# A down product in Strassen's form at the end of a fused mixer and ConvFFN layer

## What was changed

Down takes pairs of inner blocks and pairs of row blocks, and so 2 x 2 blocks of the activations, [128 x 128] each, against 2 x 2 blocks of the weights, [128 x 512] each, in seven products instead of eight. The four sums of activation blocks are made by VectorE in gate/up and stored beside the blocks, seven to a pair (`act_b`, a "unit" is its half for two row pairs); the four sums of weight blocks are made by VectorE in down. The ninth row block stays in the plain form (`rest`). A pair of inner blocks meets two of the four row pairs at step k and the other two at step k+1; the sums of PSUM banks are kept across the two pairs of a step, so that most products add two pairs before VectorE takes them over (`VISITS`, `product_order`). Four additions to `x` per visit take the place of two per row block. In gate/up the last tap of the convolution moves from VectorE to ScalarE (`tap_last`), and the buffers of split weight units go from 12 to 10. New loads, waits and memory places follow from this; the core of the diff:

```diff
         def store(t):
             f, p = divmod(t, 2)
...
             sp.wait_ge(a_ready, 2 * (t + 1))
...
-              .then_inc(a_stored[t % 2], 16)
-
...
-            sp.wait_ge(half.unit_split, 7 * NF - 2)
+            if f % 2 == 0:
+                sp.dma_start(act_b[i, p][:, 0, :], kept[p][:, 0:2 * P]).then_inc(first_stored[p].sem, 16)
+                if p == 0:
+                    sp.dma_start(act_r[i][:, 0, :], kept[p][:, 4 * P:5 * P]).then_inc(first_stored[p].sem, 16)
+            else:
+                sp.dma_start(act_b[i, p][:, 1:3, :], gc[p][:, 0:4 * P].rearrange("p (k n) -> p k n", k=2))\
+                  .then_inc(second_stored[p].sem, 16)
+                if p == 0:
+                    sp.dma_start(act_r[i][:, 1, :], gc[p][:, 4 * P:5 * P]).then_inc(second_stored[p].sem, 16)
+
+        def store_sums(t):
+            f, p = divmod(t, 2)
+            i = f // 2
+            sp.wait_ge(sums_done, f + p)
+            sp.dma_start(act_b[i, p][:, 3:5, :], kept[p][:, 0:4 * P].rearrange("p (k n) -> p k n", k=2))\
+              .then_inc(sums_stored[p].sem, 16)
+            sp.dma_start(act_b[i, p][:, 5:7, :], ends[:, :, :]).then_inc(sums_stored[p].sem, 16)
...
+        def down_head():
+            sp.wait_ge(half.unit_split, 7 * NF)
             sp.wait_ge(half.plus_step, 4 * NF)
-            Done.stored(sp, 0)
-            tiles.load_a(sp, 0)
             tiles.load_w(sp, 0)
-            Done.stored(sp, 1)
-            tiles.load_a(sp, 1)
...
+            Done.blocks(sp, 0, 1)
+            tiles.load_unit(sp, 0)
...
+        def tap_last(t):
+            f, p = divmod(t, 2)
+            out = gc[p][:, 0:2 * NP2[p]]
+            scale, bias = taps[:, f, 2:3], taps[:, f, 3:4]
...
+            n = 2 * NP2[p] if p == 0 else PROMPT - ROW0[p]
+            u = act.activation(out[:, 0:n], gp[:, ROW0[p] + 2:ROW0[p] + 2 + n], ACT.Identity, bias=bias, scale=scale)
+            if p:
+                u = act.activation(streams(out[:, n:]), gs[:, :, 2:2 + LB], ACT.Identity, bias=bias, scale=scale)
+            u.then_inc(tapped.sem, 1)
 
...
-            for src, dst in parts:
-                ins = dve.tensor_scalar(dst, src(2), tap[2], tap[3], ALU.mult, ALU.add)
-            chain.link(ins)
+            tapped.wait(dve, t + 1)
...
+            f, p = divmod(t, 2)
...
-            dve.tensor_tensor(second, bank_a(t)[:, 0:n], second, ALU.mult).then_inc(a_ready, 1)
+            if f and f % 2 == 0:
+                sums_stored[p].wait(dve, 32 * (f // 2))
+            dve.tensor_tensor(to[:, 0:n], up1[p][:, 0:n], first, ALU.mult).then_inc(a_ready, 1)
+            dve.tensor_tensor(to[:, n:2 * n], bank_a(t)[:, 0:n], second, ALU.mult).then_inc(a_ready, 1)
+
+        order = Count(dve, sum_step)
+
+        def sums(t):
+            f, p = divmod(t, 2)
+            i = f // 2
+            a11, a21 = kept[p][:, 0:2 * P], kept[p][:, 2 * P:4 * P]
+            a12, a22 = gc[p][:, 0:2 * P], gc[p][:, 2 * P:4 * P]
+            dve.wait_ge(a_ready, 2 * (t + 1))
+            first_stored[p].wait(dve, PER_PAIR[p] * (i + 1))
+            if p or i:
+                sums_stored[1 - p].wait(dve, 32 * (i + p))
+            order.link(dve.tensor_tensor(ends[:, 0, :], a21, a22, ALU.add))
+            order.link(dve.tensor_tensor(a21, a11, a21, ALU.subtract))
+            order.link(dve.tensor_tensor(a11, ends[:, 0, :], a11, ALU.subtract))
+            dve.tensor_tensor(ends[:, 1, :], a12, a11, ALU.subtract).then_inc(sums_done, 1)
 
         half.lo(dve, (0, 2))
         half.lo(dve, (0, 3))
...
-            if t == QUADS - 1:
-                tiles.rows_low(dve, 1)
-            elif t:
+            if t and (t - 1) // 2 % 2:
+                sums(t - 1)
+            if t and t + 1 < QUADS:
                 take_up1(t + 1)
-                if t == QUADS - 2:
-                    tiles.rows_low(dve, 0)
+            if t == QUADS - 2:
...
 
 
-DOWN_CHUNKS = [[0, 1], [2, 3], [4, 5]] + [[f + i for i in range(4)] for f in range(6, NF, 4)]
-DOWN_BANKS = (7, 3, 5, 4, 2, 0, 6, 1)
+VISITS = [(k, q) for k in range(PAIRS + 1) for q in ((2, 3) if k % 2 == 0 else (0, 1))]
+pairs_at = lambda k: [i for i in (k - 1, k) if 0 <= i < PAIRS]
+UNITS = [(i, k % 2 == 0) for k in range(PAIRS + 1) for i in pairs_at(k)]
+units_at = lambda k: [UNITS.index((i, k % 2 == 0)) for i in pairs_at(k)]
+RESTS = [[0]] + [[i, i + 1] for i in range(1, PAIRS, 2)]
+
+PRODUCTS = {1: (0, 0), 2: (1, 2), 3: (6, 3), 4: (2, 7), 5: (5, 4), 6: (3, 6), 7: (4, 5)}
+W_NEED = (0, 4, 2, 6, 3, 5, 7, 1)
+W_FIRST = (0, 2, 1, 3, 4, 6, 5, 7)
...
+def product_order():
+
+    order = [("rest", 0, 0), ("rest", 0, 1)]
+    for v, (k, _) in enumerate(VISITS):
+        order.append(("p", v, 1))
+        order += [("p", v - 1, 7)] if v else []
+        order += [("p", v, 5), ("p", v, 2)]
+        order += [("p", v - 1, 4)] if v else []
+        order += [("p", v, 6), ("p", v, 3)]
+        if v % 2 and k % 2 == 0 and 0 < k < PAIRS - 1:
+            order += [("rest", k // 2, side) for side in range(2)]
+    n = len(VISITS) - 1
+    return order + [("rest", len(RESTS) - 1, 0), ("p", n, 7), ("p", n, 4), ("rest", len(RESTS) - 1, 1)]
+
+
...
 class DownTiles:
 
...
+    def load_unit(self, sp, n):
+        i, p = UNITS[n]
+        if n >= 4:
+            sp.wait_ge(self.made, unit_done(n - 4))
+        sp.dma_start(self.mem_raw[f"u{n % 4}_lo"][:, :, :], self.act_b[i, int(p)]).then_inc(self.u_in[n % 4].sem, 16)
+
...
+    def weight_sum(self, dve, i, step):
+
+        raw = self.mem_raw[f"w{i % 3}_lo"]
+        if step == 0:
+            self.w_in[i % 3].wait(dve, 32 * (i // 3 + 1))
+            if i >= 3:
+                dve.wait_ge(self.made, pair_done(i - 3, True))
+            u = dve.tensor_tensor(raw[:, 4:6, :], raw[:, 1:4:2, :], raw[:, 0:2, :], ALU.subtract)
+        elif step == 1:
+            self.w_sum.wait(dve, 3 * i + 1)
+            u = dve.tensor_tensor(raw[:, 6, :], raw[:, 3, :], raw[:, 4, :], ALU.subtract)
+        else:
+            self.w_sum.wait(dve, 3 * i + 2)
+            u = dve.tensor_tensor(raw[:, 7, :], raw[:, 2, :], raw[:, 6, :], ALU.subtract)
+        u.then_inc(self.w_sum.sem, 1)
+
...
+    def weights_low(self, pool, i, n):
+        x = (W_NEED if i else W_FIRST)[n]
+        hi, lo = self.weights(i)
+        self.w_hi.wait(pool, 5 * i + W_GROUP[x] + 1)
+        self.w_sum.wait(pool, 3 * i + W_SUMS[x])
+        pool.tensor_tensor(lo[:, x, :], self.mem_raw[f"w{i % 3}_lo"][:, x, :], hi[:, x, :].bitcast(F32), ALU.subtract)\
+            .then_inc(self.w_split.sem, 1)
...
+    def unit_low(self, dve, n, half):
+        hi, lo = self.unit(n)
+        rows = slice(half * P, (half + 1) * P)
+        self.u_hi.wait(dve, n + 1)
+        dve.tensor_tensor(lo[:, :, rows], self.mem_raw[f"u{n % 4}_lo"][:, :, rows], hi[:, :, rows].bitcast(F32), ALU.subtract)\
+           .then_inc(self.u_split.sem, 1)
+
...
+        def product(v, n):
+            k, q = VISITS[v]
+            slot, form = PRODUCTS[n]
+            b = base[v % 2] + {2: 0, 5: 2, 3: 2}.get(n, 1)
+            half = q % 2
+            if n == 1:
+                if v == 0:
+                    for i in SETS[0]:
+                        done.bank_free(pe, i)
+                elif v == 1:
+                    done.bank_free(pe, SETS[1][0])
+                    added.wait(pe, summed_at[("rest", 0, 1)])
+                else:
+                    added.wait(pe, summed_at[("s", v - 2, 4)])
+                for u in units_at(k):
+                    tiles.u_split.wait(pe, LOWS.index((u, half)) + 1)
+            elif n in (6, 3):
+                added.wait(pe, summed_at[("s", v, 1)])
+            elif n == 7:
+                added.wait(pe, summed_at[("s", v, 3)])
+            elif n == 4:
+                added.wait(pe, summed_at[("s", v, 2)])
+            rows = slice(half * P, (half + 1) * P)
+            pairs = list(zip(pairs_at(k), units_at(k)))
+            for at, (i, u) in enumerate(pairs):
+                if i == k and half == 0 or k == 0 and half == 0:
+                    tiles.w_split.wait(pe, tiles.weight_at(i, form))
+                mm = mm3g(pe, ps[:, b, :], [y[:, slot, rows] for y in tiles.unit(u)], [y[:, form, :] for y in tiles.weights(i)],
+                          n in (1, 2, 5) and at == 0, at == len(pairs) - 1)
+            mm.then_inc(made, 1)
+
+        def rest(m, side):
+            if m == 0:
+                done.bank_free(pe, REST_SETS[0][side])
+            elif m == 1:
+                done.bank_free(pe, REST_SETS[1][side])
+            else:
+                added.wait(pe, summed_at[("rest", m - 1, side)])
+            for i in RESTS[m]:
+                if side == 0:
+                    tiles.r_split.wait(pe, i + 1)
+                for f in range(2):
+                    form = 2 * f + side
+                    tiles.w_split.wait(pe, tiles.weight_at(i, form))
+                    mm = mm3g(pe, rest_bank(m, side), [y[:, f, :] for y in tiles.rest(i)], [y[:, form, :] for y in tiles.weights(i)],
```

(170 more changed lines are left out.)

351 lines of the change are left out of this document (229 added, 122 removed).

## The program it belongs to

```python
def _conv_ffn(h, conv_st, w_g, w_u, conv_w, conv_b, w_d):
    g = h @ w_g                                  # [1152, 1024] @ [1024, 2816]
    u = h @ w_u
    gp = jnp.concatenate([conv_st.astype(g.dtype), g], axis=1)
    gc = conv_b + sum(conv_w[j] * gp[:, j:j + L] for j in range(FFN_CONV))
    y = (jax.nn.gelu(gc) * u) @ w_d              # [1152, 2816] @ [2816, 1024]
    return y, gp[:, -(FFN_CONV - 1):]
x = x + y
y = _rmsnorm(x, norm_f)
```

## The kernel as it stood

| | |
|---|---|
| time, median of 3 runs | 1403.08 us (1401.65 to 1404.45) |
| span of the profiled execution | 1400.4 us |
| TensorE matmul busy | 1363.7 us (97%) |
| VectorE busy | 776.8 us (55%) |
| ScalarE busy | 471.4 us (34%) |
| GpSimd busy | 520.4 us (37%) |
| TensorE in the chain that ended last | 92% |
| from 575 to 1104 us, gate/up: TensorE / VectorE busy | 519.0 / 368.5 us of 529 |
| from 1112 to 1388 us, down: TensorE / VectorE busy | 276.0 / 128.7 us of 276 |

### Its profile

One profiled execution on the slowest core, in us unless ns is written; L12 is line 12 of the kernel. 1 busy time (PEld: TensorE's weight loads), 2 busy tenths in 40 slices (PEclk: granted clock), 3 DMA queues, 4 the chain that ended last, 5 costly groups with the idle time before them and its releaser, 6 DMA issues.

```text
span 1400.4 us, 23237 instructions
## 1 busy us (share of the span) xinstructions
PE 1363.7 (97%) x9267; PEld 1236.0 (88%) x9267; DVE 776.8 (55%) x1401; ACT 471.4 (34%) x970; POOL 520.4 (37%) x496
## 2 busy tenths in 40 slices
PE   7999999999999999988999999999999999999997
PEld 6988888889998788878999999999999888888886
DVE  4444131457642455798666666666666576333435
ACT  6341242234332144664333333333333351120212
POOL 5130342457642344543444434344443261120200
PEclk9999999999999999999999999999999999999999
DMA  6222632244336765221212222121212671130203
GB/s 246 70 81 83 214 116 82 88 164 153 111 102 233 263 210 177 71 85 57 85 58 85 74 70 88 63 86 57 85 68 74 226 283 64 64 128 26 103 15 120
DMA packets 81754, 158.56 MB, mean 113 GB/s; under 512 B 6967, under 2 KB 42579, under 8 KB 81135
## 3 DMA queue, kind: packets, MB, share of 16 engines
q1 hardware_dynamic: 81503, 157.01, 32.4%
q10 hardware_dynamic: 144, 0.07, 0.0%
HBM read 110.71 MB, written 46.34 MB: 112 GB/s over the span
## 4 chain that ended last, share of the span: by engine, by line
PE 92%; DVE 3%; DMA 1%; ACT 1%; issue 1%; POOL 1%; SPq 0%; DVEq 0%; ACTq 0%; POOLq 0%
PE bank L93 17%; PE bank L95 17%; PE bank L94 17%; PE bank L110 11%; PE bank L112 11%; PE bank L111 11%; PE bank L2033 1%; PE bank L1225 1%; PE bank L1282 1%; PE bank L1300 1%; PE bank L1986 1%; DMA m_t_in<-scratch_pT 1%; PE bank L2016 1%; PE bank L2045 0%; PE bank L2015 0%
## 5 line engine op out<-in xcount | busy, mean ns | idle before, releaser
L307 POOL TENSOR_TENSOR w_lo<-w_raw,w_hi 128x512 fp32r<-128x512 f32 x75 | 109.1, 1468 | 165.4 <-ACT w_hi L302 165.4
L2747 DVE TENSOR_TENSOR d_x<-bank,d_x 128x512 f32<-128x512 f32 x126 | 85.2, 688 | 136.9 <-PE bank L95 136.8
L930 POOL TENSOR_TENSOR w_lo<-w_raw,w_hi 128x1024 fp32r<-128x1024 f32 x33 | 79.0, 2408 | 134.4 <-ACT w_hi L1007 134.4
L110 PE MATMUL bank<-f_t_hi,w_hi 128*128 128x256 f32 (+1 forms) x412 | 121.4, 295 | 4.4 <-ACT f_u L2322 2.5
L111 PE MATMUL bank<-f_t_lo,w_hi 128*128 128x256 f32 (+1 forms) x412 | 121.1, 294 | 0.0
L112 PE MATMUL bank<-f_t_hi,w_lo 128*128 128x256 f32 (+1 forms) x412 | 121.0, 294 | 0.0
L93 PE MATMUL bank<-w_hi,p_h1T_hi 128*128 128x512 f32 x288 | 114.0, 396 | 0.9 <-POOL w_lo L930 0.9
L93 PE MATMUL bank<-w_hi,d_a_hi 128*128 128x512 f32 x288 | 113.8, 395 | 0.0
L94 PE MATMUL bank<-w_lo,d_a_hi 128*128 128x512 f32 x288 | 113.7, 395 | 0.0
L95 PE MATMUL bank<-w_hi,d_a_lo 128*128 128x512 f32 x288 | 113.6, 395 | 0.0
L94 PE MATMUL bank<-w_lo,p_h1T_hi 128*128 128x512 f32 x288 | 113.0, 392 | 0.0
(11 more groups left out here) (323 smaller groups left out, 3659.7 us busy)
## 6 DMA issues: line engine op xcount, KB each, us to landing
w_raw<-in_w SPq DMA_DIRECT2D x81, 512.0 KB, 4.5
e_a_lo<-scratch_act SPq DMA_DIRECT2D x22, 576.0 KB, 6.9
scratch_pN<-p_n_out SPq DMA_DIRECT2D x36, 256.0 KB, 2.1
c_lo<-in_w SPq DMA_DIRECT2D x16, 512.0 KB, 6.5
scratch_act<-c_hi SPq DMA_DIRECT2D x22, 320.0 KB, 2.1
scratch_pT<-p_t_out SPq DMA_DIRECT2D x36, 192.0 KB, 1.9
scratch_act<-c_lo SPq DMA_DIRECT2D x22, 256.0 KB, 2.0
p_arena<-in_x SPq DMA_DIRECT2D x9, 512.0 KB, 6.0
```

The source lines that it names most:

```text
L110: pe.matmul(out, stat[0], mov[0], start=start, stop=False, skip_group_check=True)
L307: pool.tensor_tensor(lo, self.unit_source(n), hi.bitcast(F32), ALU.subtract).then_inc(self.unit_split, 1)
L930: pool.tensor_tensor(w_lo[:, i % NS_, :], raw[:, i % 2, :], w_hi[:, i % NS_, :].bitcast(F32), ALU.subtract).then_inc(g["piece_split"], 1)
L2747: dve.tensor_tensor(x, bank[DOWN_BANKS[n % 8]], x, ALU.add).then_inc(added.sem, 1)
```

## Timing with the edit

Run time went up by 0.85%.

The changed kernel takes 1.0085 times the time of the kernel before (95% interval 1.0067 to 1.0102), about 1415 us for 1403.2. Three of its four executions took 1413.3 to 1418.2 us; the fourth was disturbed (1900 us) and is left out. Forecast was 1381. The profiled execution has a span of 1411.5 us, 11.1 more than before.

What follows compares the result with a forecast made beforehand. Down was taken to be bound by TensorE: 1403.1 - 30.7 (matmuls gone) + 3 (stalls) + 2 (gate/up and handover) + 4 (end) = 1381.4 us, range 1373 to 1392.

Steps and rivals of the forecast that it cites:

- The work that goes: Down, bound by TensorE: 1056 matmuls instead of 1188, the 132 that go all on the path, 30.7 us less.
- Stalls in the steps: Down's eleven steps: VectorE's 18.5 to 22 us fit beside 22.4 us of TensorE with little slack; plus 3 us.
- Gate/up and the handover: VectorE hardly busier in gate/up; ScalarE's tap adds a hop, unit, sums and splits must be ready at once; plus 2 us.
- The end: Last two short visits of down: VectorE's adds and final scaling exceed TensorE's time; plus 4 us.
- The other side: VectorE behind in every step, 3 us in each of eleven, 0.3 us in each of 22 quads: about 1416 us; slower 0.04.

Runs made afterwards that it cites:

- the reordered kernel: Changed kernel, all work kept, handover reordered: last two quads' row sums on GpSimd, second pair's weights loaded and summed earlier, ninth row block after third product; 0.9953, 1397.7 us.

## Review

### Why the prediction was wrong

The prediction was 1381 us, the measured time about 1415. The main cause: at the handover from gate/up into down VectorE had 23.2 us of instructions and waits to get through before the first addition to `x`, and TensorE, which could run 4.9 us of matmuls without that addition, stood still for 14.9 us. With the same work in another order around the handover the kernel took 1397.7 us.

- **The work that goes.** 132 fewer matmuls at 0.233 us were to give 30.7 us. That held where down is steady: two steps take 45.1 us, and 192 matmuls alone are 44.7. The rate of TensorE and the reading that it bounds down were right.
- **Stalls in the steps.** VectorE was forecast to work 18.5 to 22 us of each 22.4 us step, and 3 us were added for stalls. It worked 17.7 us a step, and the stalls measured 1.2 us over the steady part (four waits of 0.3 us). With the weight sums of pairs 2 to 10 replaced by a constant, which took 1.5 us of VectorE's work out of each step, the kernel took 1413.4 us.
- **Gate/up and the handover: the step that failed.** One term of 2 us stood for both. Gate/up's steady part was indeed free: 22.34 us per inner block, 22.35 before, although the eight row sums of a pair took 7.4 us where 2.8 to 6.3 were forecast (with those of pairs 1 to 9 cut to a few columns the kernel took 1414.7 us). The handover was not: the last two quads took 4.9 us longer, TensorE stood 14.9 us before the fourth product and 4.8 us more in the waits behind it, 24.6 us in all. The prediction said that unit, sums and splits must be ready at once, but did not put VectorE's instructions of that piece in order. They go in one line: row sums, split, last quad, a wait for a store behind the loads of down, row sums again, two additions, weight sums, and only then the addition that TensorE needs. From the last quad's first rows to that addition VectorE took 23.2 us, 9.2 before. Moving only the three weight sums behind that addition gave about 5 us (1410.3). A second buffer that avoids the wait for the store gave about 2, not clear of noise (1413.5), and with the loads in another order as well about 7 (1408.5). The whole handover reordered, with no work left out, gave 17 to 18 us (1397.7), and with the second pair's weight sums put back behind the third addition the kernel took 1394.9 us, 0.7% less than before; these two can't be told apart by their intervals.
- **The clock** had no term. After the wait of 14.9 us seven matmuls, and after the one of 3.3 us near the end eight, came at about 0.43 us, which cost 3.0 us; the granted clock from 1142 to 1146 us was 0.59. The last quad ran slow too, after a wait of 3.9 us: 0.60 from 1118.0 to 1122.3 us. After the other waits of down, 2.6 us and less, it stayed at 1.00, and each of the twelve waits cost about 0.26 us beyond its length. Together that is the 6.2 us by which down exceeds its matmuls and waits (277.0 less 25.2 less 245.6).
- **The end: the second term too small.** 4 us were added for it. The time after the last matmul grew by 3.9 us, 8.3 to 12.2, but the last two visits also hold 4.2 us of waits and 1.5 us of matmuls at the lower clock, so it came to 9.6. VectorE's additions and scaling were given as its cause. Taking the scaling of four row blocks from VectorE shortened the wait before the last product from 3.3 to 1.7 us and changed the time by nothing that can be measured (1414.5 us); with six row blocks, in the reordered kernel, neither (1394.0 for 1394.9). What binds the end (squares, root, scaling and store of the last row blocks, in that order) was not tried apart, and stays open.
- **The other side.** The prediction's strongest way to be slower ended at 1416 us, which is what came. Its mechanism, 3 us lost in every one of eleven steps, is refuted: the number agreed by chance.

Down began 6.8 us later: 4.9 in the last two quads, 1.9 before them. Of the 1.9, a wait of 1.1 us at 717 us (gone when the row sums are cut) and 0.8 us more at 636 us, both for ScalarE's copy, are the larger part; the rest is not explained. In sum, against the 31.0 us less that 245.6 for 276.6 would be: +6.8 later start, +25.2 waits, +6.2 longer intervals between matmuls, +3.9 after the last matmul, together +11.1 us.

What keeps the reordered kernel from the forecast is of the same kind: its down begins when it did before and takes 267.5 us, of which 15.0 are waits, and 13.2 us follow the last matmul for 8.3.

### What to carry to other kernels

Where two stages bound by TensorE meet, write down the other engines' instruction lists for that piece in order, with durations, and read off when the first result that TensorE waits for is made; a busy share says nothing of it. Set that moment against how many matmuls TensorE can run without the result (here 4.9 us against 18.7). New work for an in-order engine should stand behind what releases TensorE (here about 5 us for three instructions). A small store that frees a buffer should not stand behind the large loads of the next stage; here a second buffer took its wait of 4.3 us away, and to issue it first was not tried. A form with fewer products but a dependence every few products paid in its steady part here (22.55 us a pair of inner blocks for 25.1) and has to be fed at both ends.

### What the runs showed of the hardware

- The same sum of two 128x256 blocks took VectorE 1.39 us while GpSimd was splitting weights (1117.69 to 1123.3 us; GpSimd's four splits took 5.56 us, 1.39 each) and 0.43 us when GpSimd was idle (1134.5 to 1136.3 us). Additions from PSUM kept 1.21 to 1.23 us per 1024 columns either way. Cut from 256 columns to 8, the last of the four sums in gate/up still took 1.2 us on average in the parts of 640 rows, and 0.17 us in the others: nearly all of the 1.2 was not the addition itself. The Trainium skill, page "SBUF — State Buffer", section "Who interferes with whom", says that a VectorE instruction with two SBUF inputs contends with a GpSimd instruction that reads SBUF, that this contention is an exclusive lock, and that a VectorE instruction with at most one SBUF input, outside certain fast modes, does not contend; the trace agrees. So moving row sums to GpSimd is not free: beside them, two steps of the last quad's convolution took 0.81 and 1.03 us for 0.35 and 0.62 in the changed kernel.
- A store of 256 KB issued at 1124.25 us took 10.15 us to land behind some 4 MB of loads, where such a store takes 2.6 us at the median:

```profile
1124.25 10.15 DMA scratch_blocks<-f_ends
```
- The length of a wait alone did not tell whether TensorE's lower clock would follow. Before the first product of the second step the reordered kernel waited 2.9 us and ran at 0.66 afterwards (1138 to 1143 us), the kernel with the second buffer waited 3.7 us and ran at 0.50 (1152 to 1156 us), and the one with only the weight sums moved waited 3.6 us and stayed at 1.00 (1151 to 1155 us).
